# Expert activation and the closing gate of a mixture-of-experts layer, handed over in halves and slices

**Profiler page.** The page is one execution under the profiler, slowest core; times in us unless marked ns, Lnnn a source line. Parts: engine busy times, 40 slices in busy tenths (PEclk is TensorE's granted clock), DMA queues, the critical chain, the costliest instruction groups (busy, mean ns, idle before and its releaser), DMA issues.

```text
span 1180.4 us, 11931 instructions
## 1 busy us (share of the span) xinstructions
PE 1100.1 (93%) x5049; PEld 505.8 (43%) x5049; DVE 294.3 (25%) x392; ACT 235.4 (20%) x308; POOL 29.8 (3%) x36
## 2 busy tenths in 40 slices
PE   6999999999999998989899989998999999999887
PEld 5987887633333332323232323232323232333235
DVE  4466576521111111202020202020202020211035
ACT  4555734211101020102010201020102010202033
POOL 1400000000000000000000000000000000000001
PEclk9999999999999999999999999999999999999999
DMA  9852447999999999999999999999999999999970
GB/s 313 290 214 107 161 157 286 424 420 428 434 429 432 430 430 432 432 432 432 432 433 431 431 433 431 430 435 430 431 433 433 431 431 434 421 429 428 426 331 36
DMA packets 27000, 449.52 MB, mean 381 GB/s; under 512 B 3039, under 2 KB 6779, under 8 KB 9468
## 3 DMA queue, kind: packets, MB, share of 16 engines
q1 hardware_dynamic: 25456, 444.89, 89.4%
q10 hardware_dynamic: 956, 2.36, 0.7%
q0 software_dynamic: 560, 1.86, 0.4%
HBM read 448.03 MB, written 1.07 MB: 380 GB/s over the span
## 4 chain that ended last, share of the span: by engine, by line
PE 57%; DMA 32%; DVE 8%; issue 2%; ACT 0%; DVEq 0%; SPq 0%; POOLq 0%; POOL 0%; ACTq 0%
PE ps L1396 33%; DMA ring<-in_w_moe 31%; PE ps L1082 6%; PE ps L1084 5%; PE ps L1083 5%; DVE work L1025 2%; DVE work L1021 2%; DVE work L1020 1%; PE ps L1364 1%; PE ps L1425 1%; DVE stage L1029 1%; PE ps L1456 1%; DMA ring<-in_w_in 1%; PE ps L1156 1%; PE ps L1434 1%
## 5 line engine op out<-in xcount | busy, mean ns | idle before, releaser
L1396 PE MATMUL ps<-ring,xt 128*64 128x512 f32 x2048 | 458.5, 605 | 38.9 <-DMA ring<-in_w_moe 38.9
L1396 PEld LDWEIGHTS ps<-ring,xt 128*64 128x64 f32 x2048 | 145.9, 139 | 344.2 <-issue 283.1
L1396 PE MATMUL ps<-ring,stage 128*64 128x512 f32 x1024 | 224.2, 596 | 0.0
L1020 DVE TENSOR_SCALAR work<-ps 128x512 f32<-128x512 f32 x32 | 22.0, 688 | 456.3 <-PE ps L1396 456.3
L1396 PEld LDWEIGHTS ps<-ring,stage 128*64 128x64 f32 x1024 | 72.2, 137 | 145.0 <-issue 144.4
L665 ACT ACTIVATE work<-work 128x512 f32<-128x512 f32 x32 | 20.2, 630 | 561.4 <-DVE work L1020 561.4
L1034 DVE TENSOR_TENSOR h<-h,ps 128x1024 f32<-128x1024 f32 x32 | 39.1, 1221 | 311.6 <-PE ps L1456 311.1
L751 DVE TENSOR_TENSOR w_lo<-ring,w_hi 128x2048 fp32r<-128x2048 f32 x29 | 70.4, 2426 | 49.0 <-ACT w_hi L499 48.9
L1082 PE MATMUL ps<-w_hi,x_hi 128*128 128x512 f32 (+1 forms) x160 | 62.0, 388 | 0.2 <-issue 0.2
L1084 PE MATMUL ps<-w_lo,x_hi 128*128 128x512 f32 (+1 forms) x160 | 60.7, 379 | 0.0
L1083 PE MATMUL ps<-w_hi,x_lo 128*128 128x512 f32 (+1 forms) x160 | 60.7, 379 | 0.0
(11 more groups left out here) (192 smaller groups left out, 811.8 us busy)
## 6 DMA issues: line engine op xcount, KB each, us to landing
ring<-in_w_moe SPq DMA_DIRECT2D x72, 4096.0 KB, 29.0
ring<-in_w_moe SPq DMA_DIRECT2D x48, 2048.0 KB, 23.1
ring<-in_w_in SPq DMA_DIRECT2D x10, 2048.0 KB, 7.8
ring<-in_w_out SPq DMA_DIRECT2D x2, 2048.0 KB, 7.5
ring<-in_w_ple_gate SPq DMA_DIRECT2D x2, 2048.0 KB, 35.0
ring<-in_w_in SPq DMA_DIRECT2D x3, 1024.0 KB, 9.8
ring<-in_w_gmlp_out SPq DMA_DIRECT2D x1, 2048.0 KB, 7.9
ring<-by_dist SPq DMA_DIRECT2D x1, 1536.0 KB, 10.6
```

What stands on the lines that cost most here:

```text
L1020: eng.tensor_scalar(glu[:, s, :], bank(s), LIMIT, None, ALU.min).then_inc(glu_ready, 1)
L1396: last = eng.matmul(o[r, :], x[:, r], w[:, e, cw, n0:n0 + BLKN], start=False, stop=stop, skip_group_check=True)
```

**Old kernel.**

| | us |
|---|---|
| measured, median of 3 | 1184.04 (1181.63 to 1184.85) |
| profiled execution, its own time | 1182.17 |
| its span in the profile | 1180.4 |
| TensorE busy in the span | 1100.1 (93%) |
| VectorE / ScalarE busy | 294.3 (25%) / 235.4 (20%) |
| chain that ended last: TensorE, DMA, VectorE | 57%, 32%, 8% |
| last down matmuls of the last pair end | 1141.37 |
| last gate matmul ends | 1171.98 |

**Task.**

```python
h = h + merged @ w_out[i]                      # h: 256 tokens x 1024
h = h + _moe(_rmsnorm(h, g_moe[i]), ...)       # 32 experts, top 4 of them a token
ple_gate = jax.nn.sigmoid(_rmsnorm(h, g_ple[i]) @ w_ple_gate[i])     # 1024 x 1024
h = h + ple_gate * (p[i] @ w_ple_proj[i])
return _rmsnorm(h, g_final)
...
# inside _moe, for the tokens of one expert:
gu = xe @ w_gate_up[e] + b_gate_up[e]
glu = jnp.minimum(gu[:, :D_EXPERT], SWIGLU_LIMIT)
lin = jnp.clip(gu[:, D_EXPERT:], -SWIGLU_LIMIT, SWIGLU_LIMIT)
act = glu * jax.nn.sigmoid(SWIGLU_ALPHA * glu) * (lin + 1.0)
return act @ w_down[e] + b_down[e]
```

**Change tried.**

1. In every pair the activation is transposed and copied by halves. The first half's transposes run as soon as that half is ready; the second half's, and the transposes of the next pair's rows, come after the first down load's matmuls. The biases of the down product are put ahead of the transposes.
2. The rows of the down weights are laid out so that a transposed chunk is 128 neighbouring columns of the activation; the same holds for the gate weights and `h`.
3. The last pair's combining matmul, its sum on VectorE, the transposes of `h` and the token splits go by halves of 512 columns, with the work of both token blocks interleaved.
4. The gate weights come in four loads of 1 MB and are split in eight slices of 1024 columns. ScalarE multiplies each slice by its norm weight as it makes the high part, VectorE does so in the low part. The token splits carry no norm weight and take 512 columns an operation instead of 128. ScalarE splits the first two slices between the copies of the last pair's result.

```diff
+    def gate_slice(c):
+
+        return [v[:, c % 2 * D:(c % 2 + 1) * D] for v in gate_piece(c // 2)]
+
+    def rows_half(v, b, s):
+
+        return v[:, b, 4 * s:4 * s + 4, :].rearrange("p c t -> p (c t)")
...
-        for k in range(2):
-            sp.wait_ge(moe_free, n * (2 * LOADS) + (k + 1))
-            sp.dma_start(ring[:, TURNS[k], :], w_pg[:, k * SLOT:(k + 1) * SLOT]).then_inc(ple_in[k], 16)
+        for k in range(4):
+            if k % 2 == 0:
+                sp.wait_ge(moe_free, n * (2 * LOADS) + (k // 2 + 1))
+            sp.dma_start(gate_piece(k)[0], w_pg[:, k * PIECE:(k + 1) * PIECE]).then_inc(ple_in[k], 16)
...
+        def gate_high(c):
+
+            raw, hi, _ = gate_slice(c)
+            eng.wait_ge(ple_in[c // 2], 16)
+            eng.wait_ge(moe_free, n * (2 * LOADS) + (4 if c < 4 else 6))
+            eng.activation(hi, raw, ACT.Identity, scale=cols[:, 1, c:c + 1]).then_inc(pg_high, 1)
+
         def expert_pair(i, q, ends):
 
             pair = 2 * i + q
-            for s in range(2):
+
+            def squashed(s):
+
                 eng.wait_ge(glu_ready, pair * 2 + (s + 1))
                 eng.activation(sigm[:, s, :], glu[:, s, :], ACT.Sigmoid, scale=ALPHA).then_inc(sig_ready, 1)
-            if not ends:
-                rows_gathered(pair + 1)
-            eng.wait_ge(sgT_done, pair + 1)
-            eng.activation(selgT.rearrange("p b t -> p (b t)"), bank(2)[:, 0:T], ACT.Copy).then_inc(sgT_ready, 1)
-            for s in range(2):
+
+            def act_turned(s):
+
                 eng.wait_ge(aT_done, pair * 2 + (s + 1))
                 eng.activation(actT[:, 4 * s:4 * s + 4, :].rearrange("p c t -> p (c t)"), bank(s),
                                ACT.Copy).then_inc(aT_ready, 1)
+
+            squashed(0)
+            act_turned(0)
+            squashed(1)
+            eng.wait_ge(sgT_done, pair + 1)
+            eng.activation(selgT.rearrange("p b t -> p (b t)"), bank(2)[:, 0:T], ACT.Copy).then_inc(sgT_ready, 1)
+            if not ends:
+                rows_gathered(pair + 1)
+            act_turned(1)
             if not ends:
                 gathered(pair + 1)
             eng.wait_ge(dn_half, pair + 1)
             eng.activation(ysb[:, 0:BLKN], bank(4), ACT.Copy).then_inc(y_ready, 1)
+            if ends:
+                gate_high(0)
             eng.wait_ge(moe_free, pair * LOADS + (TURN + LOADS))
             eng.activation(ysb[:, BLKN:], bank(5), ACT.Copy).then_inc(y_ready, 1)
+            if ends:
+                gate_high(1)
 
         with eng.Fori(0, before_end) as i:
             for q in range(2):
@@ -686,28 +716,23 @@
             embedded(2 * q + 1)
             expert_pair(before_end, q, q == 1)
 
-        def gate_high(q):
-
-            raw, hi, _ = gate_piece(q)
-            eng.wait_ge(ple_in[q // 2], 16)
-            eng.wait_ge(moe_free, n * (2 * LOADS) + (4 if q < 2 else 6))
-            eng.activation(hi, raw, ACT.Copy).then_inc(pg_high, 1)
-
-        def gate_tokens(t, b):
-
-            eng.wait_ge(xT_done, 3 + t)
-            for c in range(KC):
-                eng.activation(xp_hi[:, b, c, :], bank(2 * b + c // 4)[:, (c % 4) * P:(c % 4 + 1) * P], ACT.Identity,
-                               scale=cols[:, 1, c:c + 1]).then_inc(xT_ready, 1)
-
-        gate_high(0)
-        gate_high(1)
-        gate_tokens(0, 1)
+        def gate_tokens(t, b, s):
+
+            eng.wait_ge(xT_done, 3 + 2 * t + s)
+            eng.activation(rows_half(xp_hi, b, s), bank(2 * b + s), ACT.Copy).then_inc(xT_ready, 1)
+
+        gate_tokens(0, 1, 0)
         gate_high(2)
+        gate_tokens(0, 1, 1)
         gate_high(3)
-        gate_tokens(1, 0)
+        gate_high(4)
+        gate_high(5)
+        gate_tokens(1, 0, 0)
+        gate_tokens(1, 0, 1)
+        gate_high(6)
+        gate_high(7)
         for t, b in enumerate((1, 0)):
-            eng.wait_ge(comb_added, n * 4 + (1 + t))
+            eng.wait_ge(summed, NB * (t + 1))
             mean_square(4 + t, h[:, b, :], xn[:, b, :])
...
-            for b in (1, 0):
+            for b in (() if ends else (1, 0)):
                 eng.wait_ge(comb_done, pair * 2 + (2 - b))
                 eng.wait_ge(comb_added, pair * 2 + (3 - b))
                 eng.tensor_tensor(h[:, b, :], h[:, b, :], bank(2 if b else 6, 2), ALU.add).then_inc(
@@ -1039,30 +1064,41 @@
                 expert_pair(i, q, False)
         for q in range(2):
             expert_pair(before_end, q, q == 1)
-        eng.wait_ge(comb_added, n * 4 + 2)
-
-        def gate_low(q):
-
-            raw, hi, lo = gate_piece(q)
-            eng.wait_ge(pg_high, q + 1)
-            eng.tensor_tensor(lo, raw, hi.bitcast(F32), ALU.subtract).then_inc(pg_low, 1)
-
-        def gate_tokens_low(t, b, first):
-
-            eng.wait_ge(xT_ready, KC + 3 + KC * t + first + 4)
-            for c in range(first, first + 4):
-                eng.scalar_tensor_tensor(out=xp_lo[:, b, c, :], in0=bank(2 * b + c // 4)[:, (c % 4) * P:(c % 4 + 1) * P],
-                                         scalar=cols[:, 1, c:c + 1], in1=xp_hi[:, b, c, :].bitcast(F32), op0=ALU.mult,
-                                         op1=ALU.subtract).then_inc(xT_ready2, 1)
+
+        def gate_low(c):
+
+            raw, hi, lo = gate_slice(c)
+            eng.wait_ge(pg_high, c + 1)
+            eng.scalar_tensor_tensor(out=lo, in0=raw, scalar=cols[:, 1, c:c + 1], in1=hi.bitcast(F32), op0=ALU.mult,
+                                     op1=ALU.subtract).then_inc(pg_low, 1)
+
+        def gate_tokens_low(t, b, s):
+
+            eng.wait_ge(xT_ready, KC + 3 + 2 * t + s + 1)
+            eng.tensor_tensor(rows_half(xp_lo, b, s), bank(2 * b + s), rows_half(xp_hi, b, s).bitcast(F32),
+                              ALU.subtract).then_inc(xT_ready2, 1)
+
+        def last_sum(t, b, k):
+
+            part = h[:, b, k * BLKN:(k + 1) * BLKN]
+            eng.wait_ge(comb_part, NB * t + k + 1)
+            if b:
+                eng.wait_ge(comb_added, n * 4)
+            eng.tensor_tensor(part, part, bank((2 if b else 6) + k), ALU.add).then_inc(summed, 1)
 
         gate_low(0)
+        last_sum(0, 1, 0)
+        last_sum(0, 1, 1)
+        gate_low(1)
         gate_tokens_low(0, 1, 0)
-        gate_low(1)
-        gate_tokens_low(0, 1, 4)
-        gate_low(2)
-        gate_low(3)
+        last_sum(1, 0, 0)
+        last_sum(1, 0, 1)
+        gate_tokens_low(0, 1, 1)
+        for c in range(2, 8):
+            gate_low(c)
         gate_tokens_low(1, 0, 0)
-        gate_tokens_low(1, 0, 4)
+        gate_tokens_low(1, 0, 1)
+        eng.wait_ge(summed, 4)
...
-            eng.wait_ge(act_ready, pair * 2 + 2)
-            for b in range(TB):
-                last = eng.transpose(bank(2)[:, b * P:(b + 1) * P], selg[:, q, b, :], ident)
-            last.then_inc(sgT_done, 1)
-            for s in range(2):
-                for c in range(4):
-                    last = eng.transpose(bank(s)[:, c * P:(c + 1) * P], act[:, 4 * s + c::KC], ident)
-                last.then_inc(aT_done, 1)
-            if not ends:
-                gather_transposed(pair + 1)
             if q_read[0]:
                 eng.wait_ge(pp_read, q_read[0])
             if first and q == 0:
@@ -1434,13 +1460,31 @@
                 eng.matmul(bank(4 + k), pick[:, bass.ds((i % (PAIRS // 2)) * (2 * P) + q * P, P)],
                            bias[:, 2 * D + k * BLKN:2 * D + (k + 1) * BLKN], start=True, stop=False,
                            skip_group_check=True)
+
+            def act_transposed(s):
+
+                eng.wait_ge(act_ready, pair * 2 + (s + 1))
+                for c in range(4 * s, 4 * s + 4):
+                    last = eng.transpose(bank(s)[:, (c - 4 * s) * P:(c - 4 * s + 1) * P], act[:, c * P:(c + 1) * P],
+                                         ident)
+                last.then_inc(aT_done, 1)
+
+            act_transposed(0)
+            for b in range(TB):
+                last = eng.transpose(bank(2)[:, b * P:(b + 1) * P], selg[:, q, b, :], ident)
+            last.then_inc(sgT_done, 1)
             for j in range(LOADS - UPL - 1):
                 w = arrived(UPL + j)
-                eng.wait_ge(aT_ready, pair * 2 + (j // 2 + 1))
+                if j % 2 == 0:
+                    eng.wait_ge(aT_ready, pair * 2 + (j // 2 + 1))
                 for c in range(2):
                     for k in range(NB):
                         last = both(bank(4 + k), actT[:, 2 * j + c, :], w, c, k * BLKN, False)
                 last.then_inc(moe_free, 1)
+                if j == 0:
+                    act_transposed(1)
+                    if not ends:
+                        gather_transposed(pair + 1)
             w = arrived(LOADS - 1)
             for k in range(NB):
                 for c in range(2):
@@ -1450,7 +1494,7 @@
             eng.wait_ge(sgT_ready, pair + 1)
             if not ends:
                 eng.wait_ge(xg_ready, pair + 2)
-            for k in range(NB):
```

(74 more changed lines are left out.)

**Forecast.** The prediction took the transfer of weights, not TensorE, to bound the sixteen pairs. Gains of 1.8 to 3.5 plus 3.1, less 2.0, gave 2.9 to 4.6 us off 1184.04: 1180.2 us, between 1177.3 and 1184.2.

**Effect.** About level: a run takes 0.18% less time than it did.

The changed kernel takes 1181.97 us (median of 22 executions, 1179.15 to 1185.96) against 1184.12 us for the kernel before (22 executions, 1181.63 to 1186.59). The ratio is 0.9982, with a 95% interval of 0.9974 to 0.9990: 2.1 us less, between 1.2 and 3.1. It is faster, and by less than 0.3%.

The account below looks back on a forecast made before the run.

Parts of the forecast that it names:

- The fifteen pairs ahead gain nothing: First fifteen expert pairs: TensorE time saved by the earlier half activation becomes longer waits for loads, so nothing gained.
- The down product ends where the last load lets it: Last pair's down product: starts about 4 us sooner, but load landings limit the gain to 1.8 us, or 3.5.
- Down product to first gate matmul: Between down product and first gate matmul: halves and less splitting ahead cut 7.9 us to about 4.8, gaining 3.1.
- What is given back: Gate matmuls: splitting and ScalarE's late last two slices leave gaps, near 25 us instead of 22.7, giving back 2.0.
- The rival, a clock that falls so often in the fifteen pairs that TensorE lags behind the transfers: Expert pairs: longer load waits lower the clock, TensorE lags in several pairs, end near 1188 us; chance of slower 0.06.

**Why the prediction was right in direction and too large in size.**

The closing stage is the time from the common point, the first matmul on the last up load of the last expert pair, to the end of the span. The forecast was 1180.2 us, 3.8 us less than the 1184.04 it started from; measured were 1181.97 against 1184.12, 2.1 us less (1.2 to 3.1), and the closing stage shrank by 2.7 us in the traces, from 63.93 to 61.22.

**The main cause.** The kernel is faster because the stage behind the last up load got shorter, in two places: the down product of the last pair ends 1.66 us sooner, since its first half no longer waits for the whole activation, and the first gate matmul follows it by 4.56 us instead of 8.00, since sum, transposes and splits go by halves and slices. 2.46 us of that are given back in the gate matmuls, which run for 25.38 us instead of 22.92. With the tail 0.07 us shorter the sum is 1.66 + 3.44 - 2.46 + 0.07 = 2.71 us. Two kernels take the first two terms apart: with the halves of the activation alone added to the kernel before, the down product ended 1.69 us sooner and the first gate matmul still came 8.00 us behind it; with the whole change but no halves of the activation, the down product ended where it did before (24.82 us after the common point, 24.83 before) and the first gate matmul came 4.56 us behind it.

**"The fifteen pairs ahead gain nothing": right, but there was nothing saved that a wait could take back.** From the first up matmul of the first pair to the last up load of the last it took 883.22 us before and 883.19 after, at a DMA share of 1.00 and 431 GB/s. With the halves in the last pair only, the ratio to the kernel before was 0.9981, with the halves in all pairs 0.9982. But the prediction said that what the earlier half saves TensorE there turns into a longer wait for loads. It saves nothing there: gathering the next pair's rows already covered the activation, all but 4.4 us in fifteen pairs, and by halves TensorE waits 8.4 us for the copy of the first half. Its wait for loads did not grow: it was 28.6 to 35.7 us in the four kernels with halves in these pairs and 33.5 to 36.6 in the four without. Only the last pair, which has no next rows to gather, had 4.01 us of wait to win.

**The down product ends where the last load lets it: right at its lower figure.** The prediction gave 1.8 us, or 3.5 if the loads landed earlier, and its total lay in the middle. Its own rows give 1.65 without the rounding: four loads of 4.9 us and 3.65 us of matmuls behind 1116.47 end at 1139.72, and the kernel before was at 1141.37. Loads land 4.9 us apart to the very end, the fourth behind the last up load is met 19.58 us after that one, and its matmuls take 3.65: a gain of 1.66 us. That the landing is the limit was shown by cutting the last two down loads to half their bytes, a kernel that leaves half of those weights out: with the same matmuls the product then ended at 20.91 us after the common point instead of 23.17, and the kernel took 1179.83 us. The upper figure of 3.5 had no row behind it. Taken at its middle, 2.65, this term was 1.0 us too large, the largest error of the sum. The Trainium skill, "DMA: Bandwidth & Descriptors", section "Queues, rings and completion order", says that each DMA engine takes the descriptors of a ring in their order, though a later one may finish its write first. The trace agrees with the first part, as a load of 0.5 MB issued behind the gate weights at 1126.32 us took 23.1 us to land, while the output's four stores of 0.25 MB, at the end of the kernel, took 2.0 us (median).

**Down product to first gate matmul: 3.1 us forecast, 3.44 measured.** The error is 0.3 us, the other way. The halves of VectorE's sum took 0.68 us each, and the first slice of weights was split in 1.15 us on ScalarE and 1.28 on VectorE. Which of the parts (sum, transposes, splits, the early slices) brings how much of the 3.44 us was not taken apart.

**What is given back: 2.0 us forecast, 2.46 measured, the second error of the sum.** The prediction put the gate matmuls at 25 us instead of 22.7 and wrote 2.0 for it, where the difference is 2.3; they took 25.38 instead of 22.92. With 1.65, 3.1 and 2.3 its own rows sum to 2.45 us, nearer to the 2.71 of the traces and the 2.1 of the times than the 3.8 it gave. It named the place, slices 6 and 7 of the gate weights behind the second token block on ScalarE. The order on that engine opened a gap of 1.81 us on TensorE ahead of slice 6, with ScalarE idle for 4.43 us while it waited for the transposes. With the two slices put ahead of that block, and nothing else changed, the gap was gone: from the down product's end to the last gate matmul it took 27.83 us instead of 29.94, the closing stage 59.10 us, and the kernel 1180.64 us.

**The rival, a clock that falls so often in the fifteen pairs that TensorE lags behind the transfers: did not happen, but a falling clock costs time at the end.** The granted clock in those pairs was 0.98 after and 0.99 before, the DMA share 1.00 in both, and they took the same time. Behind the gap in the gate stage it was another matter. In the changed kernel with the whole activation waited for again, the clock fell to 0.50 (1.2 GHz instead of 2.4) behind the same gap of 1.8 us, and 60 matmuls took 15.5 us instead of 13.9. With the gap closed as well, the clock stayed at 1.00 and the closing stage was 60.73 us instead of 64.55: 3.8 us, of which 2.1 are what the order costs with halves too, and about 1.6 the clock.

**The parts one by one.** The closing part is all of the change but the halves of the activation. With the halves alone added to the kernel before, the closing stage took 62.21 us, 1.7 less (ratio 0.9990, 0.9978 to 1.0001). The closing part alone gave 64.55 us, 0.6 more than before, with the slow clock in it, at a ratio of 1.0007 (0.9998 to 1.0016); about 1.0 less than before if its 1.6 us of slow clock are taken out. With its order mended it gave 60.73 us, 3.2 less, at a ratio of 0.9973. So as it was written the closing part was worth 1.0 us, less than the halves, or where the clock fell nothing, and one order on ScalarE held back 2.1 us of it, or more where the clock fell.

**What stays open.** Why the clock fell behind the gap in one kernel and not in three others with the same gap, and how often it does so in executions that were not profiled: the changed kernel's profile shows no fall there, its 22 times spread over 6.8 us, and the opening stage alone moves by 2 us and more. The timed gain with the mended order, 3.3 us (2.2 to 4.4), is under the 4.8 us between the two closing stages; no trace here shows where the rest goes. And with the mended order the halves are not seen in the times: the ratios are 0.9972 with them and 0.9973 without, where the closing stages differ by 1.6 us.

**What to carry to other kernels.**

Where transfers run at full rate, as in this kernel, expect a dependency taken off the compute engine to be worth something only at the end, here behind the last up load, and there no more than the next landings allow: add landing interval by landing interval up to the last load, add its matmuls, and take that as the end, with no allowance for luck. When work is cut in halves and slices, the order on each in-order engine becomes the new dependency: look for an operation that waits for another engine with ready work queued behind it, as ScalarE's second token block stood ahead of slices 6 and 7. And when two single traces differ by less than the executions do, compare them from a common point near the change, not by their spans.

**What the runs showed of the hardware that I had not expected.**

- One gap of 1.8 us in a stretch of gate matmuls is followed by an unchanged clock of 1.00 in three traces (the whole change, halves in the last pair only, half-size last loads) and by 0.50 for about 3.5 us in a fourth (no halves), where TensorE had also stood 4.01 us some 33 us earlier. The program from the gap on is the same in all four. It made the gap's price 1.8 us in one and 3.4 us in the other. The Trainium skill, "TensorE: Matmul & The Clock Gate", section "Part 1: The HAM clock gate (the "warmup" mystery)", says that the engine runs at half or full clock by its recent activity, and that the number of slow matmuls at a kernel's start differs from run to run. The traces show both levels; at this gap the number of slow matmuls differs too, between kernels with the same instructions from the gap on.
- The 4.01 us in which TensorE waited for the activation left the clock at 1.00 while it stood still; it fell behind it, to 0.74 in the two microseconds with the transposes and 0.50 in the next two, in the first down matmuls (windows of the kernel before):

```profile
1122.00:1124.00 2.00, 0.00 (x0) 0.00 (x0) 1.85 (x3) 0.53 (x1) 0.00 (x0) 1.00 1.02 434
1124.00:1126.00 2.00, 1.87 (x12) 1.50 (x12) 0.00 (x0) 1.22 (x3) 0.00 (x0) 0.74 1.04 442
1126.00:1128.00 2.00, 2.00 (x6) 0.53 (x6) 0.00 (x0) 0.36 (x1) 0.00 (x0) 0.50 0.99 414
```

  In this kernel the 64 down matmuls behind it took 14.86 us. With the halves and the half-size last loads the clock stayed at 1.00 there.
- A group's busy time can mislead where a change cuts it in two. The 120 transposes of the activation in the fifteen pairs were busy 15.7 us before, in groups of eight, and 18.9 after, in groups of four. But from a group's start to the next matmul it took 0.88 us for eight before, and 0.43 and 0.49 for twice four after, some 0.05 us a pair more: each group's busy time holds the end of its last matmul, which overlaps with what follows (TensorE's timeline in the first pair, before and then after):

```profile
265.14 1.04 PE L1425 MATMUL ps<-const,stage 128*128 128x128 f32 x8
266.02 1.06 PE L1364 MATMUL ps<-const,xt 128*128 128x128 f32 x8
```

```profile
267.19 0.60 PE L1468 MATMUL ps<-const,stage 128*128 128x128 f32 x4
267.62 0.38 PE L1474 MATMUL ps<-const,late 128*128 128x128 f32 x2
...
272.15 0.66 PE L1468 MATMUL ps<-const,stage 128*128 128x128 f32 x4
272.64 1.04 PE L1400 MATMUL ps<-const,xt 128*128 128x128 f32 x8
```
